# Attention heads taken in pairs, one from each key head, in a two-layer hybrid trunk

**Profile.** The page is one execution under the profiler, slowest core; times in us unless marked ns, Lnnn a source line. Parts: engine busy times, 40 slices in busy tenths (PEclk is TensorE's granted clock), DMA queues, the critical chain, the costliest instruction groups (busy, mean ns, idle before and its releaser), DMA issues.

```text
span 1995.9 us, 21852 instructions
## 1 busy us (share of the span) xinstructions
PE 1739.7 (87%) x7601; PEld 1148.4 (58%) x7601; DVE 993.1 (50%) x1483; ACT 766.1 (38%) x1198; POOL 311.0 (16%) x309
## 2 busy tenths in 40 slices
PE   2889999989999998499999848999889985999994
PEld 0344446556767646377667514485568943666663
DVE  0243324664011124488888555335621235888885
ACT  0201113342222202377777502113323214877873
POOL 4012000002323200211111010200035401111111
PEclk8789998999999998699999967998989987999997
DMA  9922220000132123399999986231004354999994
GB/s 300 378 73 85 85 79 6 1 1 1 43 127 85 43 85 119 122 368 367 376 376 375 381 329 245 85 127 43 1 0 169 133 184 149 366 382 377 377 383 173
DMA packets 157264, 369.05 MB, mean 185 GB/s; under 512 B 5575, under 2 KB 10164, under 8 KB 157188
## 3 DMA queue, kind: packets, MB, share of 16 engines
q1 hardware_dynamic: 145624, 332.09, 46.0%
q0 software_dynamic: 11200, 35.93, 5.5%
q10 hardware_dynamic: 364, 0.03, 0.0%
HBM read 350.17 MB, written 17.85 MB: 184 GB/s over the span
## 4 chain that ended last, share of the span: by engine, by line
PE 59%; DMA 20%; DVE 12%; issue 5%; ACT 3%; POOL 1%; SPq 0%; DVEq 0%; POOLq 0%; ACTq 0%
PE bank L1586 31%; PE bank L1814 17%; DMA ring<-in_exp_w 14%; PE bank L1748 3%; DMA ring<-in_ada_w 2%; DVE parts_r L1483 2%; PE bank L1698 2%; PE bank L1757 2%; DVE HT L1118 2%; ACT parts_r L1014 1%; DVE rows_r L1483 1%; DMA R<-yrows,GIDX 1%; DVE R L1323 1%; DMA yrows<-R 1%; PE bank L1669 1%
## 5 line engine op out<-in xcount | busy, mean ns | idle before, releaser
L1814 PE MATMUL bank<-parts_r 128*96 128x512 f32 (+3 forms) x2496 | 572.5, 380 | 41.2 <-DVE parts_r L1483 24.0
L1814 PEld LDWEIGHTS bank<-parts_r 128*96 128x96 f32 (+2 forms) x2496 | 402.6, 178 | 170.2 <-DVE parts_r L1483 37.3
L1483 DVE TENSOR_TENSOR parts_r<-ring,parts_r 128x1024 fp32r<-128x1024 f32 x288 | 338.4, 1217 | 72.7 <-ACT parts_r L1014 72.4
L1014 ACT CAST parts_r<-ring 128x1024 fp32r<-128x1024 f32 x288 | 293.5, 1051 | 91.0 <-DMA ring<-in_exp_w 57.4
L1586 PE MATMUL bank<-ring,HT 128*128 128x512 f32 x320 | 143.8, 612 | 7.9 <-DVE HT L1118 7.9
L1814 PE MATMUL bank<-rows_r,parts_r 128*112 128x512 f32 (+1 forms) x576 | 148.4, 393 | 0.0
L1483 DVE TENSOR_TENSOR rows_r<-ring,rows_r 128x1024 fp32r<-128x1024 f32 x96 | 117.3, 1222 | 23.4 <-ACT rows_r L1014 23.1
L1586 PEld LDWEIGHTS bank<-R 128*128 128x128 f32 x640 | 81.9, 197 | 78.2 <-DVE R L1323 45.6
L1586 PE MATMUL bank<-R,ring 128*128 128x512 f32 (+1 forms) x384 | 125.9, 486 | 0.0
L1586 PE MATMUL bank<-HT,ring 128*128 128x512 f32 (+1 forms) x384 | 124.2, 486 | 0.0
L770 POOL DMA_INDIRECT R<-xrows,IDX x32 | 59.1, 1846 | 384.1 <-PE bank L1896 376.6
(11 more groups left out here) (210 smaller groups left out, 1885.5 us busy)
## 6 DMA issues: line engine op xcount, KB each, us to landing
ring<-in_exp_w SPq DMA_DIRECT2D x96, 2048.0 KB, 12.0
ring<-in_ada_w SPq DMA_DIRECT2D x24, 2048.0 KB, 13.4
ring<-in_w_in SPq DMA_DIRECT2D x22, 2048.0 KB, 8.0
ring<-in_w_branch SPq DMA_DIRECT2D x6, 2048.0 KB, 7.7
ring<-in_w_out SPq DMA_DIRECT2D x4, 2048.0 KB, 8.0
yrows<-R POOLq DMA_DIRECT2D x16, 448.0 KB, 7.5
yrows<-R POOLq DMA_DIRECT2D x16, 384.0 KB, 7.0
ring<-in_w_in SPq DMA_DIRECT2D x4, 1024.0 KB, 10.3
```

Source lines behind the costliest of these rows:

```text
L1014: nc.scalar.copy(WP[b][:, 0, :], src).then_inc(chunk_high, 1)
L1483: tt(WP[b][:, 1, :], src, WP[b][:, 0, :].bitcast(F32), ALU.subtract).then_inc(chunk_low, 1)
L1814: ins = mm(dst, a[p], b[q], start=(first and i == 0), stop=(last and i == 2))
```

**Old kernel.**

- measured time, median of 3 runs: 1992.54 us (1991.85 to 1995.69)
- time of the profiled execution: 1997.88 us
- its span: 1995.9 us
- granted TensorE clock, mean: 0.934
- TensorE matmul busy: 1739.7 us (87%)
- VectorE busy: 993.1 us (50%)
- ScalarE busy: 766.1 us (38%)
- score products' matmul records (L1748): 192, the first at 296.5 us, the last at 1434.7 us
- TensorE on the chain that ended last: 59%, L1748 3%

**Task.**

```python
def gqa_attend(q, k, v, sink=None, mask=None):
    s = jnp.einsum('bqkgd,bskd->bkgqs', q, k).astype(F32) * ATTN_SCALE
    if mask is not None:
        s = jnp.where(mask, s, NEG_INF)
    if sink is not None:
        sk = jnp.broadcast_to(sink.astype(F32)[:, :, None, None], s.shape[:-1] + (1,))
        p = jax.nn.softmax(jnp.concatenate([s, sk], axis=-1), axis=-1)[..., :-1]
    else:
        p = jax.nn.softmax(s, axis=-1)
    return jnp.einsum('bkgqs,bskd->bqkgd', p.astype(v.dtype), v)
```

**Change tried.** The list of units now runs through the four heads of a key head and within them through the two key heads: 0, 4, 1, 5, 2, 6, 3, 7. The steps go by pairs of units: two S, two O, two PT. The lags are one and two pairs instead of two and three units, and YAT follows one pair behind the last O. The number of buffers and of PSUM banks, and which bank set each step uses, stay as they are.

```diff
 def attention_units(l):
-    return [(kind, t, h) for kind in range(2) for t in range(tiles_of(l)) for h in range(HEADS)]
+    return [(kind, t, r + 4 * g) for kind in range(2) for t in range(tiles_of(l)) for r in range(4) for g in range(2)]
...
-LAG_PT, LAG_O = 2, 3
+LAG_PT, LAG_O = 1, 2
 
 
 def attention_steps(l):
 
     units = attention_units(l)
+    pairs = [units[i:i + 2] for i in range(0, len(units), 2)]
     steps = []
-    for i in range(len(units) + LAG_O + 2):
-        if i < len(units):
-            steps.append(("S", *units[i]))
-        if 0 <= i - LAG_O < len(units):
-            steps.append(("O", *units[i - LAG_O]))
-        if 0 <= i - LAG_PT < len(units):
-            steps.append(("PT", *units[i - LAG_PT]))
-        j = i - LAG_O - 2
-        if 0 <= j < len(units) and units[j][2] == HEADS - 1:
-            steps.append(("YAT", *units[j][:2]))
+    for i in range(len(pairs) + LAG_O + 2):
+        if i < len(pairs):
+            steps += [("S", *u) for u in pairs[i]]
+        if 0 <= i - LAG_O < len(pairs):
+            steps += [("O", *u) for u in pairs[i - LAG_O]]
+        if 0 <= i - LAG_PT < len(pairs):
+            steps += [("PT", *u) for u in pairs[i - LAG_PT]]
+        j = i - LAG_O - 1
+        if 0 <= j < len(pairs) and pairs[j][1][2] == HEADS - 1:
+            steps.append(("YAT", *pairs[j][1][:2]))
     return steps
```

**Estimate beforehand.** TensorE was taken to bound the attention stages, VectorE the windowed kind after the change. Savings of 8.3, 4 and 4 us were summed to 16 us, with about 1 us for filling and draining: 1977 us, range 1958 to 1991.

**Effect.** The kernel now needs 2.4% less time.

The median went from 1994.12 us (1991.85 to 1996.12, 4 runs) to 1944.92 us (1941.06 to 1946.89, 4 runs): a ratio of 0.9757, 95% interval 0.9733 to 0.9782.

A forecast was written before the change was run, and what follows sets the result against it.

The forecast's parts named there:

- TensorE sets the pace in the attention, and what it saves there reaches the end: Attention stages of both layers: a 512-key unit takes TensorE 2.57 us; the summed saving of 16 us should reach the end.
- A pair saves one record, 0.52 us, of the 1.05 us of a score product: Attention without mask, 512 keys: side-by-side score products overlap by about one record, 0.52 us; 16 pairs give 8.3 us.
- carried over from the modulation products: Overlap size read from modulation products on four column groups: 8 take 3.64 us, about 0.45 us each; row halves likewise.
- full overlap: Score products on two row halves overlap fully: the saving doubles, to about 1960 us; no separate chance given.
- Nothing else changes, since the steps keep their number and size: Attention stages: score products, transposes and value products keep number and size; only score products standing side by side changes.
- TensorE waits for VectorE's copies: Coarser pipeline, with no row-half overlap: TensorE waits, 0.25 us a pair over 48 pairs, 2004 us; slower given 0.06.
- In the windowed kind with 512 keys VectorE becomes the limit at 4.8 us a pair, against 5.15 now: Windowed attention: VectorE limits at 4.8 us a pair; 16 pairs give at most 0.35 us each, counted as 4 us.
- Pairs with 256 keys save 0.25 us: Attention with 256 keys: half the columns, so an estimated 0.25 us for each of 16 pairs, 4 us.

**Why the prediction was wrong, and what takes the time away.**

The kernel is faster by 49 us (1994.12 to 1944.92 us), and 51.5 us of the difference between the two traces lie in the two attention stages (252.0 to 200.5 us). There are two causes, and the run with the pair schedule but both heads of a pair on one key head parts them. It took 1960.85 us against 1993.38 us, and its stages 220.0 us.

- **The larger cause is the schedule itself, 32 us of the 51.5.** Equal steps now stand in twos, so TensorE changes half as often between the score products, which have 64 rows, and the value products and transposes, which have 128. Each such change costs 0.19 us: with two changes instead of four a pair with 512 keys takes 4.77 us instead of 5.15. Over 48 pairs that is an estimate of 18 us, and TensorE's busy time in the stages fell by 18.0 us. With the transposes still in twos but a value step between the two score products, four changes again, the pair took 5.16 us. The other 14.0 us are waits: before, value products waited 16.1 us for VectorE's copies, with pairs on one key head 3.3 us, as a copy then has the rest of its pair's transposes and two score products to be ready in, and not one score product.
- **The second cause is the overlap of score products on different row halves, 31.4 us gross and 19.5 us net.** From the schedule alone to the full change TensorE's busy time in the stages fell from 212.6 to 181.2 us. But its idle time rose from 7.4 to 19.4 us. About 5 us of the 19.5 go with a higher granted clock (last part of this section); by medians on one chip the overlap is worth 13.1 us (1946.05 against 1959.13 us).

The steps of the prediction, one by one:

- *TensorE sets the pace in the attention, and what it saves there reaches the end.* Right: the spans differ by 54.8 us, the stages by 51.5.
- *A pair saves one record, 0.52 us, of the 1.05 us of a score product.* Wrong, and this is the first step that failed. The four records of a pair take 1.13 us; against the schedule alone the pair with 512 keys goes from 4.77 to 3.91 us. The overlap saves 0.86 us, two records, and the whole pair 1.24 us.
- *Why that step failed: it was carried over from the modulation products*, 8 of which take 3.64 us on four column groups of the array, set against 8 x 1.05 = 8.4 us for lone products. The 3.64 us were measured at the lower clock and the 1.05 us at the full one. Another group of 16 such records in the trace of before, the first four of them from 88.11 to 88.50 us, and busy time and granted clock (the third number from the end) of this group, of the group that the forecast used, and of one attention unit:

```profile
88.11 1.92 PE L1698 MATMUL bank<-ring,CC 128*32 128x512 f32 x16
```

```profile
88.11 0.64 PE L1698 MATMUL bank<-ring,CC 128*32 128x512 f32 x4
```

```profile
88.11:89.96 1.85, 1.85 (x18) 0.41 (x17) 1.68 (x1) 0.00 (x0) 0.00 (x0) 1.00 1.05 386
1198.39:1201.96 3.57, 3.57 (x17) 0.59 (x16) 3.25 (x5) 0.00 (x0) 0.00 (x0) 0.50 1.02 376
322.55:325.12 2.57, 2.57 (x15) 1.65 (x14) 1.38 (x2) 0.49 (x3) 0.00 (x0) 1.00 0.00 0
```

  At a granted clock of 1.00 the 8 products take 1.92 us, and the next step starts after 1.85 us, 0.23 us a product; at 0.50 they take 3.64 us. Four records are under way at once, and each group of four takes 1.85 / 4 = 0.46 us, about what one score record alone has (0.43 us: two more of them on the same rows add 0.86 us to a step). So the column groups overlap fully at full speed, and so do the row halves. Read at the same clock, the trace before pointed to full overlap, the case that the forecast priced at about 1960 us and did not expect.
- *Nothing else changes, since the steps keep their number and size.* Wrong, the second and larger failure, 32 of the 51.5 us: the sum had no term for changes between 64-row and 128-row steps, nor for TensorE's waits for VectorE, which it took for a risk. The coarser pipeline was named as the way to a slower kernel, "TensorE waits for VectorE's copies"; in truth these waits fell from 16.1 to 3.3 us with the pair schedule. Even with the overlap priced in full, at about 1960 us, the forecast would have stayed 15 us above the measured 1944.92 us.
- *In the windowed kind with 512 keys VectorE becomes the limit at 4.8 us a pair, against 5.15 now.* The limit was right: four pairs of layer 1 take 1380.67 - 1361.61 = 19.06 us, 4.77 each, and VectorE is busy for 17.75 us of them, with 0.03 to 0.05 us between its 39 instructions. The "now" was wrong. It was taken from a quiet stretch; with waits behind the normalisation and the YAT step eight units took 1429.01 - 1406.52 = 22.49 us, 5.62 a pair. So a pair saves 0.86 us there and not 0.35.
- *Pairs with 256 keys save 0.25 us.* They save 0.88 where nothing waits: before, the score products of two such units start at 431.27 and 432.79 us, 2 x 1.52 us for two; after, a pair takes 344.89 - 342.73 = 2.16 us. Before:

```profile
431.27 0.70 PE L1748 MATMUL bank<-R 64*128 64x256 f32 x2
...
432.79 0.70 PE L1748 MATMUL bank<-R 64*128 64x256 f32 x2
```

  After:

```profile
342.73 0.70 PE L1749 MATMUL bank<-R 64*128 64x256 f32 x4
343.36 1.16 PE L1587 MATMUL bank<-R 128*128 128x128 f32 x8
344.36 0.60 PE L1758 MATMUL bank<-ident,R 128*128 128x128 f32 x4
344.89 0.70 PE L1749 MATMUL bank<-R 64*128 64x256 f32 x4
```

  The forecast had scaled down a saving that was already too small.

What the overlap gives back: with the key heads in turn, both are normalised one behind the other, ahead of VectorE's copies. In the timeline of after, VectorE's normalisation and copies around 361 us, and the value products that wait for them:

```profile
360.61 0.18 DVE L1336 RECIPROCAL AT<-AT 128x4 f32<-128x4 f32 x1
...
360.82 0.42 DVE L1341 TENSOR_TENSOR YA<-bank,AT 128x256 f32<-128x256 f32 x1
...
361.28 0.18 DVE L1336 RECIPROCAL AT<-AT 128x4 f32<-128x4 f32 x1
361.50 0.42 DVE L1341 TENSOR_TENSOR YA<-bank,AT 128x256 f32<-128x256 f32 x1
...
361.95 1.42 DVE L1324 COPY R<-bank 128x512 f32<-128x512 f32 x2
...
362.79 3.55 PE L1587 MATMUL bank<-R 128*128 128x128 f32 x16 [1.29 <-DVE R L1324]
```

TensorE waits 1.29 us, and with the score products overlapped it has less to do meanwhile. Waits of this kind are 12.3 us in both layers of the changed kernel against 3.3 us with pairs on one key head. The 16 records behind the wait take 3.55 us, not 2.05: the granted clock is 0.55 in this stretch, near the lower level of 1.2 GHz. The same happens at 382.93 us behind a wait of 1.68 us, and costs about 1.5 us each time (3.55 and 3.64 us against 2.05). A wait of this length is not always followed by the lower clock: in layer 1 TensorE waits 1.29 and 1.68 us too, and the 16 records behind take 2.02 us both times. With these waits and the lower clock the windowed part with 512 keys in layer 0 is no shorter with the overlap (39.0 us) than without it (37.1 us). That the double normalisation causes these waits is read from the order of the rows; no run took it away.

The two conditions of the overlap were tried one by one. The head order alone, with the old unit-by-unit steps, gave a ratio of 0.9962 (0.9930 to 0.9995). With the head order and the pair lags but a value step between the two score products the kernel took 1979.66 us (0.9940), a pair with 512 keys 5.16 us: the two score products must be neighbours in TensorE's program.

The Trainium skill, "TensorEngine Tiling (Array Packing)", section "Key Properties", says that different tiles can execute in parallel. The trace agrees, with 1.13 us for four records. The Trainium skill also says in that section that changing the tiling mode drains TensorE. The 0.19 us at each change between 64 and 128 rows, and none from value products to transposes, which both have 128, fit that; that the change of mode is the whole of the 0.19 us no run here shows.

The granted clock has a part in the stage times. In the first stretch with 512 keys of layer 0 and of layer 1 it is 0.85 and 0.88 before (44.9 and 44.0 us long), 0.95 and 0.90 after (32.0 and 33.1 us), and 0.83 and 0.84 with pairs on one key head (40.8 and 41.5 us); the windowed part of layer 0 after has 0.91 (39.0 us), and all other stretches 1.00. With the levels 1.00 and 0.50 that is an estimate of 24, 17 and 27 us at the lower level. Half of that is lost time, as work at the lower level takes about twice as long (the 16 modulation records 3.64 against 1.92 us). So about 3.5 of the 51.5 us, and about 5 of the 19.5 us between the schedule alone and the full change, go with the clock. In the two traces from one chip the estimate is 13 us at the lower level with the overlap and 27 us without it; this takes 7 us off the 20.0 us between their stages and leaves 13, as the medians have it.

What stays open: whether the overlap itself brings the higher clock at the start of the stages. Both traces with the overlap have it (0.96 and 0.96 in the whole stages of layer 0 and 1, 0.96 and 0.98 on the one chip, against 0.95 and 0.92 both times without), but no run isolates it.

**What to carry to other kernels.**

Price a new order of the same work by two terms that its durations don't hold: the fixed cost at each change between matmul products of 64 rows and of 128 (here 0.19 us, 0.38 us a pair), and the slack that each dependence gets, counted from the steps that stand between producer and consumer. Products with 64 rows that lie on different row halves ran together at full speed here when they were direct neighbours and not otherwise. Before you carry an overlap or a price over from another place in the trace, read the granted clock at both places: 16 records of one kind took 1.92 us at 1.00 and 3.64 us at 0.50.

**What the runs showed of the hardware that had not been expected.**

- Matmul records on four column groups, 128 rows and 512 columns in float32, run four at a time at full speed: 16 of them take 1.92 us at a granted clock of 1.00 (3.64 us at 0.50). Records on two row halves do the same two at a time, four in 1.13 us.
- At the start of a pair two records are under way at once (x2 from 322.8 to 323.3 us), where one product alone has one.
- A change between products of 64 rows and of 128 costs TensorE 0.19 us even where nothing waits for another engine, and the change from value products to transposes, both of 128 rows, nothing that the rows show (8 value records take 1.09 us before a score product and 1.00 us before transposes).
